# Expert slots in units of 32 by rank over 46 passes, and the modulation bias as one row

### What is the reference?

```python
m = jax.nn.silu(c) @ w_mod[i] + b_mod[i]            # six rows of 1024, for each layer
mc = jax.nn.silu(c_ctx) @ w_mod[i] + b_mod[i]       # context tokens, layer 0
...
scores = jax.nn.sigmoid(h @ w_router)               # (512, 64), 8 groups of 8
# 4 groups of 8 experts are kept, then the 8 best experts per token
_, eidx = lax.top_k(jnp.where(emask, biased, -jnp.inf), TOP_K)
wts = take(scores, eidx) / sum * ROUTED_SCALE
for each expert e, over its tokens x:               # w_gate, w_up (1024, 256), w_down (256, 1024)
    a = jax.nn.silu(x @ w_gate[e]) * (x @ w_up[e])
    y = (a @ w_down[e]) * wt
out = shared(h) + segment_sum(y)
```

### What was edited?

Slots are given in units of 32 ("lanes", four to a pass). By rank the experts get: ranks 0 and 1 128, ranks 2 to 5 192, 6 to 13 128, 14 to 37 96, 38 to 59 64, 60 to 63 32; 5888 slots in all, which are 46 passes. `load_order` groups sizes that fill whole passes and orders the groups so that experts per pass stay even; ranks 14 to 37 come first behind ranks 0 and 1, the larger ones towards the end. The pieces of a pass all have one width, the largest of 128, 64 and 32 at which no piece holds two experts: with the order as it comes out, 14 passes are one piece, 18 are two, 14 are four. A ring slot is released by its expert's last pass. The overflow loop is skipped as a whole when there is no overflow. The bound on overflow passes goes from 34 to 38.

The modulation's bias is loaded as one row on one partition at the start, ahead of the weights, and is added by a matmul with a row of ones into the first lane; the copies in all partitions and their 4.2 MB of writes are gone, and VectorE copies where it added.

```diff
--- before.py
+++ after.py
@@ -44,11 +44,9 @@
 ROUTED_SCALE = 2.5
 
 RING = 4
-CYCLES = E // RING
-NP = 3 * CYCLES
-NS = 2 * CYCLES
-OVER = 34
-NBLK = NP + OVER
+LANE = 32
+LANES = P // LANE
+OVER = 38
 FEW = 8
 PK = 4
 CG = 6
@@ -59,23 +57,37 @@
 R_MASK, R_COS, R_SIN, R_END = 0, 384, 640, 896
 
 
-def rank_of(q):
-
-    cycle, part = divmod(q, RING)
-    return 2 * cycle + part if part < 2 else NS + 2 * cycle + part - 2
-
-
-def lane_of(q):
-
-    cycle, part = divmod(q, RING)
-    if part < 2:
-        return 3 * cycle + part, 0, P
-    return 3 * cycle + 2, 64 * (part - 2), 64 * (part - 1)
+def load_order():
+
+    sizes = [4] * 2 + [6] * 4 + [4] * 8 + [3] * 24 + [2] * 22 + [1] * 4
+    free = {s: [r for r in range(2, E) if sizes[r] == s] for s in (6, 4, 3, 2, 1)}
+    left = [[6, 2]] * 4 + [[4]] * 8 + [[3] * 4] * 5 + [[3, 1]] * 4 + [[2, 2]] * 9
+    order, lanes = [(0, 4), (1, 4)], 8
+    while left:
+        even = E / sum(sizes)
+        group = min(left, key=lambda g: (abs(len(order) + len(g) - (lanes + sum(g)) * even), len(g)))
+        left.remove(group)
+        order += [(free[s].pop(0), s) for s in group]
+        lanes += sum(group)
+    return order
+
+
+ORDER = load_order()
+FIRST = [sum(s for _, s in ORDER[:q]) for q in range(E + 1)]
+NP = FIRST[E] // LANES
+NBLK = NP + OVER
 
 
 def lanes_of(n):
 
-    return [(q, *lane_of(q)[1:]) for q in range(E) if lane_of(q)[0] == n]
+    owner = [next(q for q in range(E) if FIRST[q] <= n * LANES + a < FIRST[q + 1]) for a in range(LANES)]
+    size = next(s for s in (4, 2, 1) if all(len({*owner[a:a + s]}) == 1 for a in range(0, LANES, s)))
+    return [(owner[a], a * LANE, (a + size) * LANE) for a in range(0, LANES, size)]
+
+
+def last_pass(q):
+
+    return (FIRST[q + 1] - 1) // LANES
 
 
 def constants():
@@ -88,10 +100,9 @@
     g = np.arange(GROUPS)
     small[:, C_LT:C_LT + 64] = (g[None, :] < g[:, None]).reshape(1, 64)
     for q in range(E):
-        n, lo, hi = lane_of(q)
-        small[:, C_RANK + q] = rank_of(q)
-        small[:, C_BASE + q] = n * P + lo
-        small[:, C_CAP + q] = hi - lo
+        small[:, C_RANK + q] = ORDER[q][0]
+        small[:, C_BASE + q] = FIRST[q] * LANE
+        small[:, C_CAP + q] = ORDER[q][1] * LANE
     e = np.arange(E)
     key = np.where(e < 2, 4096.0 * (2 - e), 0.0) - e / 128.0
     small[:, C_KEY:C_KEY + E] = key[None, :]
@@ -286,6 +297,7 @@
         PICK = A3(52, 2, P)
         MROWS = [A(53, 512), A(55, 512)]
         MROW1 = A(90, 512)
+        BMOD = [HT[0:1, :, :].rearrange("p k t -> p (k t)"), A(80, 2 * D, 1)]
         MODC = A(112, 2 * D)
         CX = A3(64, NC, D)
         HC = A3(72, NC, D)
@@ -327,14 +339,14 @@
 
 
         def sp_setup(sp):
+            sp.dma_start(BMOD[0], b_mod[0:1, 0:4 * D]).then_inc(sem("bmod_in"), 16)
+            sp.dma_start(BMOD[1], b_mod[0:1, 4 * D:6 * D]).then_inc(sem("bmod_in"), 16)
             sp_dense(sp, 0)
             sp.dma_start(ccol[:, 0:8], c.rearrange("a (p k) -> p (a k)", k=KD)).then_inc(sem("consts_in"), 16)
             sp.dma_start(ccol[:, 8:16], c_ctx.rearrange("(p k) -> p k", k=KD)).then_inc(sem("consts_in"), 16)
             sp.dma_start(K[:, :], c_small).then_inc(sem("consts_in"), 16)
             for n in range(1, SLOTS):
                 sp_dense(sp, n)
-            sp.dma_start(MODR[:, :], b_mod[0:1, :].to_broadcast([P, 6 * D])).then_inc(sem("bmod_in"), 16)
-            sp.dma_start(MODC, b_mod[0:1, 0:2 * D].to_broadcast([P, 2 * D])).then_inc(sem("bmod_in"), 16)
 
         def sp_layer0(sp):
             sp.dma_start(X[:, :, :], x[0].rearrange("(m p) d -> p m d", p=P)).then_inc(sem("x_in"), 16)
@@ -385,11 +397,13 @@
 
             return 2 * n if n < 4 else n + 4
 
-        def pe_lanes(pe, bank, w, done):
+        def pe_lanes(pe, bank, w, done, bias=None):
 
             for step in range(2):
                 for lane in range(4):
                     k = 2 * lane + step
+                    if bias is not None and (step, lane) == (1, 0):
+                        pe.matmul(ps[0:32, bank, :], ones[0:1, 0:32], bias, start=False, stop=False)
                     mm = pe.matmul(ps[32 * lane:32 * lane + 32, bank, :], cpad[:, k, :], w[:, k, :],
                                    start=step == 0, stop=step == 1)
             mm.then_inc(sem(done), 1)
@@ -398,11 +412,13 @@
 
 
             pe.wait_ge(sem("consts_made"), 6)
+            pe.wait_ge(sem("bmod_in"), 32)
 
             def rows(n):
                 w_wait(pe, W_MOD[0][n])
                 wait(pe, "mod_rows_out", n if n >= 2 else 0)
-                pe_lanes(pe, 6 + n % 2, W(W_MOD[0][n], KD, 512), "mod_rows_mm")
+                row = BMOD[n // 8][:, n % 8 * 512:n % 8 * 512 + 512]
+                pe_lanes(pe, 6 + n % 2, W(W_MOD[0][n], KD, 512), "mod_rows_mm", row)
                 used(pe, "mod_rows_mm", n + 1)
 
             def spread(n):
@@ -464,12 +480,11 @@
         MOD_0 = [(n, dst) for n in range(12) for dst in ([MODR, MODC] if n < 4 else [MODR])]
 
         def dve_mod(dve, steps):
-            dve.wait_ge(sem("bmod_in"), 32)
             for t in steps:
                 n, dst = MOD_0[t]
                 dve.wait_ge(sem("mod_mm"), t + 1)
                 d = dst[:, n * 512:(n + 1) * 512]
-                dve.tensor_tensor(d, ps[:, mod_bank(t), :], d, ALU.add).then_inc(sem("mod_add"), 1)
+                dve.tensor_copy(d, ps[:, mod_bank(t), :]).then_inc(sem("mod_add"), 1)
             dve.wait_ge(sem("mod_add"), t + 1)
 
 
@@ -1001,14 +1016,14 @@
                 if q == 3:
                     sp.wait_ge(sem("dense_used"), W_SH[l] + 1)
                 if q >= RING:
-                    sp.wait_ge(sem(f"gu_m_{l}"), lane_of(q - RING)[0] + 1)
+                    sp.wait_ge(sem(f"gu_m_{l}"), last_pass(q - RING) + 1)
                 if q not in ids:
                     ids[q] = sp_expert_id(sp, l, q)
                 sp_gate_up(sp, l, ids[q], q % RING)
 
             def down(q):
                 if q >= RING:
-                    sp.wait_ge(sem(f"y_mm_{l}"), 2 * lane_of(q - RING)[0] + 2)
+                    sp.wait_ge(sem(f"y_mm_{l}"), 2 * last_pass(q - RING) + 2)
                 sp_down(sp, l, ids[q], q % RING)
 
             sp.wait_ge(sem("dense_used"), W_OUT[l][1] + 1)
@@ -1032,7 +1047,7 @@
                 down(q - 1)
             down(E - 1)
             sp.wait_ge(sem("tables"), 3 * l + 3)
-            sp.wait_ge(sem(f"y_mm_{l}"), 2 * lane_of(E - 2)[0] + 2)
+            sp.wait_ge(sem(f"y_mm_{l}"), 2 * last_pass(E - 2) + 2)
             sp.dma_start(WSD, ws_down[l].rearrange("(p k) n -> p k n", k=2)).then_inc(sem("ws_in"), 16)
             nov = sp_nov(sp, l)
 
@@ -1050,8 +1065,9 @@
 
         def over_loop(eng, nov, pair):
 
-            with eng.Fori(0, FEW // 2) as i:
-                pair(i)
+            with eng.If(nov > 0):
+                with eng.Fori(0, FEW // 2) as i:
+                    pair(i)
             with eng.If(nov > FEW):
                 with eng.Fori(FEW // 2, OVER // 2) as i:
                     pair(i)
@@ -1286,7 +1302,7 @@
 
         def pe_gate_up(pe, l, n, p, lanes):
             pe.wait_ge(sem(f"xt_out_{l}"), n * 2 + 2)
-            for s, turn, lo, hi in lanes:
+            for s, turn in {s: turn for s, turn, lo, hi in lanes}.items():
                 pe.wait_ge(sem(f"wgu{s}_{l}"), turn * 32)
             for k in range(KD):
                 for s, turn, lo, hi in lanes:
@@ -1341,7 +1357,7 @@
             def over(i):
                 for p in range(2):
                     n, q = i * 2 + p + NP, 1 - p
-                    block = [(OVER_SLOT[p], i + CYCLES + 1, 0, P)]
+                    block = [(OVER_SLOT[p], i + E // RING + 1, 0, P)]
                     with pe.If(nov > i * 2 + p):
                         pe_gate_up(pe, l, n, p, block)
                         with pe.If(nov > i * 2 + p + 1):
```

### Where does the old version spend its time?

One profiled execution on the slowest core, in us unless ns is written; L12 is line 12 of the kernel. 1 busy time (PEld: TensorE's weight loads), 2 busy tenths in 40 slices (PEclk: granted clock), 3 DMA queues, 4 the chain that ended last, 5 costly groups with the idle time before them and its releaser, 6 DMA issues.

```text
span 2509.6 us, 21984 instructions
## 1 busy us (share of the span) xinstructions
PE 2239.7 (89%) x7676; PEld 1077.5 (43%) x7676; DVE 857.8 (34%) x1446; ACT 442.3 (18%) x880; POOL 236.5 (9%) x220
## 2 busy tenths in 40 slices
PE   3798889989999999986779999999799999999956
PEld 1444445544444444433335445445444444444422
DVE  1524443553111111110468668664431111111105
ACT  1103332111111111111122212111011111111111
POOL 0000000011111111110001000000021111111100
PEclk8899888989999999997889999999899999999978
DMA  9623441349999999965731111033499999999747
GB/s 378 247 97 114 142 146 62 134 192 399 421 414 414 394 392 383 382 269 211 265 126 46 47 34 46 0 113 134 158 391 421 410 402 405 386 377 400 286 187 254
DMA packets 156872, 632.19 MB, mean 252 GB/s; under 512 B 22985, under 2 KB 44609, under 8 KB 105058
## 3 DMA queue, kind: packets, MB, share of 16 engines
q1 hardware_dynamic: 127684, 563.72, 57.5%
q0 software_dynamic: 29088, 67.16, 6.8%
HBM read 610.32 MB, written 59.27 MB: 267 GB/s over the span
## 4 chain that ended last, share of the span: by engine, by line
PE 58%; DMA 27%; DVE 8%; issue 3%; SPq 2%; ACT 1%; POOLq 0%; POOL 0%; DVEq 0%; ACTq 0%; PEldq 0%
DMA arena<-in_w_up 21%; PE ps L1293 16%; PE ps L1312 8%; PE ps L1751 5%; PE ps L854 4%; PE ps L551 3%; PE ps L1803 3%; PE ps L1824 2%; PE ps L1284 2%; PE ps L744 2%; PE ps L1560 2%; DMA arena<-h_rows,arena 1%; PE ps L393 1%; PE ps L1245 1%; DMA features_major<-expert_rows 1%
## 5 line engine op out<-in xcount | busy, mean ns | idle before, releaser
L1293 PE MATMUL ps<-arena 128*64 128x512 f32 (+1 forms) x1616 | 504.5, 611 | 46.9 <-DMA arena<-in_w_up 43.1
L1312 PE MATMUL ps<-arena 128*128 128x512 f32 (+1 forms) x1064 | 369.0, 599 | 4.8 <-ACT arena L1366 3.3
L1293 PEld LDWEIGHTS ps<-arena 128*64 128x64 f32 (+1 forms) x1616 | 196.8, 161 | 309.6 <-issue 307.0
L1416 DVE TENSOR_TENSOR arena<-arena,ps 128x256 f32<-128x256 f32 x101 | 61.8, 612 | 723.9 <-ACT arena L1362 723.9
L1460 POOL DMA_INDIRECT arena<-h_rows,arena x101 | 102.9, 1018 | 1324.9 <-DVEq L1185 677.9
L1293 PE MATMUL ps<-modulation_rows,arena 128*128 128x512 f32 x512 | 225.1, 592 | 0.1
L1312 PEld LDWEIGHTS ps<-arena 128*128 128x128 f32 (+1 forms) x1064 | 135.0, 165 | 168.5 <-issue 166.6
L1422 DVE COPY arena<-ps 128x512 f32<-128x512 f32 x101 | 69.9, 692 | 302.0 <-PE ps L1312 302.0
L1751 PE MATMUL ps<-features_major,arena 128*128 128x512 f32 x384 | 167.8, 593 | 0.0
L1362 ACT ACTIVATE arena<-ps 128x256 f32<-128x256 f32 x101 | 38.9, 385 | 728.0 <-PE ps L1293 728.0
L1284 PE MATMUL ps<-constants,arena 128*128 128x128 f32 x808 | 111.0, 282 | 42.2 <-DMA arena<-h_rows,arena 42.2
(11 more groups left out here) (304 smaller groups left out, 2148.5 us busy)
## 6 DMA issues: line engine op xcount, KB each, us to landing
arena<-in_w_down SPq DMA_DIRECT2D x133, 1024.0 KB, 19.0
arena<-in_w_gate SPq DMA_DIRECT2D x101, 1024.0 KB, 10.4
arena<-in_w_up SPq DMA_DIRECT2D x101, 1024.0 KB, 20.1
arena<-in_w_mod SPq DMA_DIRECT2D x24, 2048.0 KB, 9.9
modulation_rows<-in_w_gate SPq DMA_DIRECT2D x32, 1024.0 KB, 12.2
modulation_rows<-in_w_up SPq DMA_DIRECT2D x32, 1024.0 KB, 23.1
features_major<-expert_rows SPq DMA_DIRECT2D x44, 512.0 KB, 5.1
arena<-in_w_in_c SPq DMA_DIRECT2D x12, 1024.0 KB, 5.3
```

Source lines behind the costliest of these rows:

```text
L1293: mm = pe.matmul(ps[lo:hi, 2 + p, :].rearrange("p (h f) -> p h f", h=2), EXT[p][:, k, lo:hi], WGU[s][:, :, k, :], start=k == 0, stop=k == ...
L1312: mm = pe.matmul(ps[lo:hi, 5 + h, :], EAT[p][:, k, lo:hi], WD[s][:, k, h * 512:(h + 1) * 512], start=k == 0, stop=k == 1)
```

### How fast was the old version?

| what | value |
|---|---|
| median of three runs | 2525.41 us |
| profiled execution | 2511.41 us, span 2509.6 us |
| TensorE matmul busy | 2239.7 us, 89% of the span |
| VectorE, ScalarE, GpSimd busy | 857.8, 442.3, 236.5 us |
| DMA moved | 632.19 MB, mean 252 GB/s |
| gathers of expert rows, both layers | 101 (so 5 beyond the 2 x 48 passes) |
| chain that ended last | PE 58%, DMA 27% (of it 21% expert weights), DVE 8% |
| TensorE waited at line 1293 (gate and up) for weights | 43.1 us, 22 times |
| TensorE waited at line 1284 (turn of gathered rows) for gathers | 42.2 us, 5 times |
| TensorE waited at line 393 (modulation) for weights | 30.7 us, 7 times |

### What happened to the run time?

Run time went down by 5.0%.

The kernel after takes 2401.3 us (median of four runs, 2394.78 to 2405.32) where the kernel before, run beside it, takes 2526.74 us. The ratio is 0.950, with a 95% interval of 0.9474 to 0.9526. The profiled execution took 2394.78 us.

The account below looks back on a forecast made before the run. It took TensorE and the DMA engines together to bound the two expert stages. Its terms gave 2525 - 106 - 10 - 10 = 2399 us, with 9 us allowed for remaining overflow 2408 us, 8 times in 10 between 2380 and 2445.

Parts of the forecast that it names:

- this term: Behind both layers' ordinary passes: all five serial overflow passes vanish, 65.2 us in layer 0 and 43.2 us in layer 1, -108 us.
- the experts just behind rank 31: Expert stages: ranks 32 to 37, with 64 slots, most likely overflowed; 96 slots should leave no overflow in either layer.
- The 9 us allowed for a remaining overflow pass: Expert stages: 9 us added for one overflow pass remaining in about one case of three.
- a gain of 5 us per layer: Ordinary expert loop: two passes fewer per layer, but all weights still loaded through full DMA engines; -5 us per layer.
- some 10 us more per layer: Ordinary passes with four 32-wide pieces: gate and up 7.7 us; 14 such passes some 10 us dearer per layer, down included.
- took off 24 and put back 10: Ordinary loop's TensorE time per layer: two passes fewer save about 24 us, 14 four-piece passes cost some 10 us more.
- -10 us for the missing bias copies: Kernel start: 4.2 MB of bias copies no longer compete with the modulation's weights, which TensorE waits for; -10 us.
- The idle time before the combine: Between ordinary passes and combine: about 2 us of new idle time once the overflow passes are gone.
- -106 - 10 - 10 + 9: Whole kernel: overflow less new idle time -106, ordinary loops -10, start -10, allowance for a remaining overflow pass +9 us.

### Why the time fell by 125 us, and where the prediction was right and wrong

**The main cause is that the four busiest ranks behind the two fixed ones got 192 slots, and with that five overflow passes vanished.** They had stood serially behind the ordinary passes, 65.2 us in layer 0 (three) and 43.1 us in layer 1 (two). With 192 slots for ranks 2 to 5 alone, and otherwise the slots of before, the kernel took 2430 us beside 2521.5 us and had no overflow. With everything of the change but 128 slots for those four ranks, the five passes were back, again as 70.6 and 43.5 us, and the kernel took 2486 us. By the medians that is 85 to 91 of the 125 us. The other parts of the change together brought the rest: with all of them and only these slots put back, the kernel was still 35 us faster than before (ratio 0.9851, 0.9791 to 0.9911, so 22 to 53 us).

**The size of this term was right (-108 us), the reason given for it was wrong.** The prediction took the overflow to come from the experts just behind rank 31, which had 64 slots. With the change in place but ranks 32 to 37 at 64 slots again nothing overflowed and the time was 2396.6 us. The count of gathers, 101, says how many overflow passes there are, not whose they are. The term came out right by luck, because the change happened to widen both ends. The 9 us allowed for a remaining overflow pass was not needed.

**Two passes fewer brought nothing, and what the loop gained came from elsewhere.** The prediction expected a gain of 5 us per layer from having fewer ordinary passes, and no more because the weights still come through full DMA engines; the passes gained 9.1 and 9.7 us. That the loading of weights holds the loop back was right, that the count brings the gain was not. With 48 passes instead of 46 and the rest of the change in place they took 574.9 and 576.4 us, against 576.3 and 578.2 us: no longer. TensorE was busy 17.2 us more in layer 0 and waited 18.7 us less for weights, at a DMA share of 0.96 both times. So the 9 us do not come from the count: the kernel before also has 48 passes, but takes 585.4 us in layer 0, waits 22.7 us of it for weights and moves 382 GB/s, where the 48 passes with the new sizes and order wait 3.8 us and move 390. Nor do they come from the bias: with its row in the kernel before these passes took 585.5 us, with the copies back in the kernel after 574.4 us. What is left is how sizes and order feed the loads; which of the two does it was not separated. With 50 passes (only ranks 2 to 5 widened) TensorE bounds the loop: it takes 594.1 us, of which TensorE is busy 583.6. The page "DMA: Bandwidth & Descriptors" of the Trainium skill, section "Where 436 GB/s comes from", puts the ceiling of the 16 engines' ports at 435 GB/s. The traces agree as far as they go: no slice in the pages of the eight profiled kernels is above 421 GB/s.

**Four pieces of 32 ran side by side at no cost, but the passes as a whole got dearer.** The prediction put the gate and up of such a pass at 7.7 us and the 14 such passes at some 10 us more per layer. Their gate and up took 7.07 us, as against 7.03 us for one piece of 128 and 7.09 us for two of 64. "TensorEngine Tiling (Array Packing)" of the Trainium skill, "Key Properties", says that tiles operate independently and can run matmuls in parallel, and the 7.07 us agree. Yet TensorE was busy 561.7 us for the 48 passes of layer 0 before and 553.2 us for the 46 after, 8.5 us less, where the prediction took off 24 and put back 10. Per pass that is 12.03 rather than 11.70 us, 15 us over 46 passes. It is not only the passes of four pieces: from one gate and up to the next, the timeline of the kernel after has 11.96 us for one of these and 11.99 us for the pass of two pieces behind it, against 11.59 us for a pass of one piece:

```profile
1743.65 7.13 PE L1309 MATMUL ps<-modulation_rows,arena 128*128 128x512 f32 x16
...
1755.24 7.07 PE L1309 MATMUL ps<-arena 128*32 128x512 f32 x64
...
1766.93 0.63 PE L1309 MATMUL ps<-arena 128*32 128x512 f32 x3
...
1778.89 0.64 PE L1309 MATMUL ps<-modulation_rows,arena 128*64 128x512 f32 x1
...
1790.88 7.07 PE L1309 MATMUL ps<-arena 128*32 128x512 f32 x64
```

What makes the passes dearer was not tested. It need not show in the loop's length, as the 17.2 us more of TensorE time with 48 passes did not.

**The start gained 8 us, and by the traces lost it again.** The prediction took -10 us for the missing bias copies. The first turn (TensorE's first transposition, which waits for the finished modulation rows) did come 8.2 us earlier, and TensorE waited 13.6 rather than 30.7 us for the modulation's weights; part of this 17 us went into matmuls, which with the bias's own among them kept TensorE busy 59.3 rather than 48.0 us up to there. But the stretch from there to the store of the normalised rows of layer 0, whose work is the same, took 390.8 rather than 380.6 us at a mean granted clock of 0.87 rather than 0.90. The windows of this stretch, before and then after, where the numbers behind the second one are the busy time of TensorE's matmuls, its weight loads, VectorE, ScalarE and GpSimd, then the granted clock, the DMA share and GB/s:

```profile
98.40:479.00 380.60, 348.66 (x1399) 194.23 (x1400) 140.60 (x329) 98.10 (x220) 0.00 (x0) 0.90 0.30 103
```

```profile
90.20:481.00 390.80, 359.26 (x1397) 199.18 (x1397) 140.38 (x329) 98.03 (x220) 0.00 (x0) 0.87 0.29 101
```

VectorE and ScalarE are as busy as before; TensorE alone is busy 10.6 us longer for the same instructions. All eight profiled kernels fall in line: the five with the bias row took 391 to 396 us here at a clock of 0.86 or 0.87, the three with the copies 369 to 386 us at 0.88 to 0.93. Yet timed alone in the kernel before, the row brought 0.43% (0.12 to 0.75%), 9 us by the medians. With the copies put back in the kernel after, the time was 2390.3 us, ratio to the kernel before 0.9489 (0.9435 to 0.9544) beside 0.950 with the row, so there its worth did not show. One trace per kernel cannot settle how much of the gain the clock takes back on average; that stays open, as does whether the start has any part in the clock here.

**The idle time before the combine was put at 2 us; it was 6.8.** In layer 0 it grew from 9.9 to 17.7 us, in layer 1 it fell from 12.1 to 11.1. Issues on SyncE's queue in the kernel after, and pieces of the chain that ended last:

```profile
1119.18 0.34 SPq L1051 DMA_DIRECT2D arena<-in_ws_down  x1
1120.59 0.34 SPq L2012 DMA_DIRECT2D modulation_rows<-modulation  x1
...
1133.03 1.75 SPq L1541 DMA_DIRECT2D features_major<-expert_rows  x4
```

```profile
1120.18 12.80 DMA expert_rows<-arena
...
1133.03 3.58 DMA features_major<-expert_rows
```

The shared expert's weights (1 MB) and layer 1's modulation rows (2.5 MB) are now asked for at the moment of the last scatter, which took 12.8 us, against 2.5 us in the kernel before. There the same queue asked for these rows earlier, while overflow passes still ran, and the last scatter came 34 us later:

```profile
1157.75 0.34 SPq L1996 DMA_DIRECT2D modulation_rows<-modulation  x1
...
1196.37 1.75 SPq L1525 DMA_DIRECT2D features_major<-expert_rows  x4
```

In layer 1, where the shared expert's weights are asked for just as late but no modulation rows follow, the gap did not grow. The three kernels with overflow have 9.9 to 10.6 us here in layer 0, also the one with all of the change but the 192 slots; the five without have 16.5 to 17.7 us. So the overflow passes had hidden a load that now shows. That it is this load is a reading of the traces, as no run took it away. The skipping of the overflow loop works the other way: before, the chain that ended last spent the 2.0 us behind the last scatter of layer 0 on GpSimd's queue, in the loop's empty iterations; in the kernel after it is 0.05 us. This part was not timed alone either.

**The sum:** predicted -106 - 10 - 10 + 9 = -117 us; the profiled spans give -116.6 us and the medians -125.4 us. That the spans agree so well is luck. In them the overflow with its idle time gave -101.5 us (not -106), the ordinary passes -18.8 (not -10), the stretch up to the first gate and up +3.2 (not -10), and nothing stands for the +9; these misses cancel.

### What carries over to other kernels?

Before costing a change in capacities, find out which bucket overflows: a count of extra passes doesn't say it, and two ends of a ranking can both be suspects. A serial tail behind a pipelined loop was worth nearly its whole length here, about 22 us per pass, while two passes inside a loop that waits for its weights were worth nothing. When a tail goes, look at the loads that it hid.

### What did the runs show of the hardware?

A gate and up in one piece of 128 columns, in 2 of 64 and in 4 of 32 took 7.03, 7.09 and 7.07 us, in float32 and for the same 128 rows. The stretch between the first turn and layer 0's router, with the same instructions in eight kernels, took from 369.4 us at a mean granted clock of 0.93 to 395.6 us at 0.86, a spread of 26 us that is larger than most terms of the prediction. The single profiled execution of the kernel before (2511.41 us) was itself 14 us under the median of the three timed runs.
